# Shifted activation tiles and interleaved gate and up products in three feed forwards

### What is the reference?

```python
up = causal_dwconv(rms_norm(x, norm2_g) @ w_up, ffn_conv_w, ffn_conv_b)
gate, val = jnp.split(up, 2, axis=-1)
x = x + (jax.nn.gelu(gate) * val) @ w_down
...
def conv_ffn(xn, w_gate, conv_w, conv_b, w_up, w_down):
    S = xn.shape[1]
    g = xn @ w_gate
    gp = jnp.pad(g, ((0, 0), (CONV_WIDTH - 1, 0), (0, 0)))
    gc = conv_b + sum(conv_w[j] * gp[:, j:j + S] for j in range(CONV_WIDTH))
    h = jax.nn.gelu(gc, approximate=False) * (xn @ w_up)
    return h @ w_down
```

### What does the change do?

The four tiles that hold the activations' high and low parts become 8 elements longer, and the feed forwards read and write them from an offset: 4 elements (16 bytes) in the first, none in the second, 2 elements (8 bytes) in the third. Because each tile is 32 bytes longer, every tile allocated behind one of them also moves. In the second feed forward, in all blocks but the first, the matmuls of gate and up alternate, and so do their two banks; both chunks are waited for ahead of the first matmul.

```diff
+SHIFT = {0: 0, 1: 4, 2: 0, 3: 0, 4: 0, 5: 2}
...
-        h_high = sb("h_high", [P, DT, S], F32R)
-        h_low = sb("h_low", [P, DT, S], F32R)
-        r_high = sb("r_high", [P, RT, S], F32R)
-        r_low = sb("r_low", [P, RT, S], F32R)
+        h_high_all = sb("h_high", [P, DT * S + 8], F32R)
+        h_low_all = sb("h_low", [P, DT * S + 8], F32R)
+        r_high_all = sb("r_high", [P, RT * S + 8], F32R)
+        r_low_all = sb("r_low", [P, RT * S + 8], F32R)
+
+        def shifted(tile, n):
+
+            count = (tile.shape[1] - 8) // S
+            return tile[:, n:n + count * S].rearrange("p (k t) -> p k t", t=S)
+
+        h_high, h_low, r_high, r_low = (shifted(t, 0) for t in (h_high_all, h_low_all, r_high_all, r_low_all))
...
             def feed_forward(n, acc_use):
                 base, s0, blocks = BASE[f"ffn{n}"], FFN_STEP0[n], FFN_BLOCKS[n]
+                hh, hl, rh, rl = (shifted(t, SHIFT[2 * n + 1]) for t in (h_high_all, h_low_all, r_high_all, r_low_all))
+
+                def both_at_once(j, c, turn=0):
+                    for which in range(2):
+                        chunk_here(c + which, turn)
+                    for k in range(DT):
+                        wide = slice(k * P, (k + 1) * P)
+                        for w, h, start, stop in ((w_high, hh, k == 0, False), (w_high, hl, False, False),
+                                                  (w_low, hh, False, k == DT - 1)):
+                            for which in range(2):
+                                last = mm(bank[2 * which + j % 2][:, 0:S], w[:, (c + which) % RING, wide], h[:, k, :],
+                                          start=start, stop=stop, skip_group_check=True)
+                                if stop:
+                                    last.then_inc(chunk_used, 1)
 
                 def gate_and_up(j, c, turn=0, first=False):
+                    if n == 1 and not first:
+                        both_at_once(j, c, turn)
+                        return
...
                             last = split_product(bank[2 * which + j % 2][:, 0:S], c + which, k * P,
-                                                 h_high[:, k, :], h_low[:, k, :], k == 0, k == DT - 1)
+                                                 hh[:, k, :], hl[:, k, :], k == 0, k == DT - 1)
...
-                    row_chunk(c, r_high[:, j % 2, :], r_low[:, j % 2, :], first=first, last=last,
+                    row_chunk(c, rh[:, j % 2, :], rl[:, j % 2, :], first=first, last=last,
                               sum_next=sum_next)
```

More of the change, by code:

```diff
@@ L1022, in norm @@
                     if n < 6:
+                        hh = shifted(h_high_all, SHIFT[n])
                         for k in (2 * p, 2 * p + 1):
-                            ins = fn(h_high[:, k, :], x[:, k, :], ACT.Identity, scale=par("norm", n * DT + k, 1))
+                            ins = fn(hh[:, k, :], x[:, k, :], ACT.Identity, scale=par("norm", n * DT + k, 1))
                         ins.then_inc(h_high_ready, 1)
@@ L1089, in step @@
                     act.wait_ge(hidden_ready, k + (s0 + j + 1))
-                    fn(r_high[:, j % 2, :], hidden[:, j % 2, :], ACT.Copy).then_inc(hid_high, 1)
+                    fn(shifted(r_high_all, SHIFT[2 * n + 1])[:, j % 2, :], hidden[:, j % 2, :], ACT.Copy).then_inc(hid_high, 1)
                     if j == 0:
@@ L1392, in norm @@
                         dve.wait_ge(h_high_ready, H_N[n] + p)
+                        hh, hl = (shifted(t, SHIFT[n]) for t in (h_high_all, h_low_all))
                         for k in (2 * p - 2, 2 * p - 1):
-                            ins = v.scalar_tensor_tensor(h_low[:, k, :], x[:, k, :], par("norm", n * DT + k, 1),
-                                                         f(h_high[:, k, :]), ALU.mult, ALU.subtract)
+                            ins = v.scalar_tensor_tensor(hl[:, k, :], x[:, k, :], par("norm", n * DT + k, 1),
+                                                         f(hh[:, k, :]), ALU.mult, ALU.subtract)
                         ins.then_inc(h_low_ready, 1)
@@ L1476, in hidden_low @@
                 def hidden_low(j, k):
-                    low(r_low[:, j % 2, :], hidden[:, j % 2, :], r_high[:, j % 2, :], hid_high,
+                    rh, rl = (shifted(t, SHIFT[2 * n + 1]) for t in (r_high_all, r_low_all))
+                    low(rl[:, j % 2, :], hidden[:, j % 2, :], rh[:, j % 2, :], hid_high,
                         k + (s0 + j + 1), hid_low)
```

### What does the profiler show before the change?

The page is one execution under the profiler, slowest core; times in us unless marked ns, Lnnn a source line. Parts: engine busy times, 40 slices in busy tenths (PEclk is TensorE's granted clock), DMA queues, the critical chain, the costliest instruction groups (busy, mean ns, idle before and its releaser), DMA issues.

```text
span 1286.1 us, 25540 instructions
## 1 busy us (share of the span) xinstructions
PE 1206.1 (94%) x9657; PEld 1169.6 (91%) x9657; DVE 936.0 (73%) x1583; ACT 681.4 (53%) x1186; POOL 17.4 (1%) x14
## 2 busy tenths in 40 slices
PE   5998998998989899999899999999998899999996
PEld 5998998988989899999899899999998789999996
DVE  5787888466676788888868767766776886766775
ACT  5756764333355555555644555455454645545542
POOL 1000000000000000000000010000000100000000
PEclk9999998899999999999999999999998999999998
DMA  6674544322224465565465126565544413656660
GB/s 215 188 219 135 180 132 144 116 70 83 67 80 151 164 184 189 182 186 189 131 197 164 34 84 198 188 185 182 191 134 151 127 34 128 188 191 181 187 187 33
DMA packets 53060, 191.89 MB, mean 149 GB/s; under 512 B 6016, under 2 KB 6016, under 8 KB 52864
## 3 DMA queue, kind: packets, MB, share of 16 engines
q1 hardware_dynamic: 52704, 189.82, 47.5%
q10 hardware_dynamic: 288, 1.12, 0.2%
HBM read 189.87 MB, written 1.05 MB: 148 GB/s over the span
## 4 chain that ended last, share of the span: by engine, by line
PE 72%; DVE 14%; ACT 6%; issue 4%; DMA 3%; DVEq 0%; SPq 0%; ACTq 0%
PE bank L488 21%; PE bank L489 20%; PE bank L490 20%; DVE w_low L1356 4%; DMA w_raw<-weight_stream 3%; ACT w_high L982 2%; PE bank L582 2%; PE bank L593 1%; PE bank L605 1%; PE bank L581 1%; DVE r_low L1380 1%; PE bank L607 1%; PE bank L606 1%; DVE arena L1589 1%; PE bank L496 1%
## 5 line engine op out<-in xcount | busy, mean ns | idle before, releaser
L1356 DVE TENSOR_TENSOR w_low<-w_raw,w_high 128x1024 fp32r<-128x1024 f32 x358 | 436.7, 1224 | 194.1 <-ACT w_high L982 190.6
L982 ACT ACTIVATE w_high<-w_raw 128x1024 fp32r<-128x1024 f32 x358 | 377.2, 1059 | 354.9 <-PE bank L490 312.8
L488 PE MATMUL bank<-h_high,w_high 128*128 128x256 f32 x1824 | 522.9, 287 | 19.4 <-DVE h_low L1394 13.1
L489 PE MATMUL bank<-h_low,w_high 128*128 128x256 f32 x1824 | 514.1, 282 | 0.0
L490 PE MATMUL bank<-h_high,w_low 128*128 128x256 f32 x1824 | 513.5, 282 | 0.0
L488 PEld LDWEIGHTS bank<-h_high,w_high 128*128 128x128 f32 x1824 | 347.3, 190 | 23.3 <-issue 14.0
L489 PEld LDWEIGHTS bank<-h_low,w_high 128*128 128x128 f32 x1824 | 347.0, 190 | 0.6
L490 PEld LDWEIGHTS bank<-h_high,w_low 128*128 128x128 f32 x1824 | 346.7, 190 | 0.0
L488 PE MATMUL bank<-r_high,w_high 128*128 128x256 f32 x886 | 252.7, 285 | 19.3 <-DVE r_low L1380 10.5
L489 PE MATMUL bank<-r_low,w_high 128*128 128x256 f32 x886 | 250.0, 282 | 0.0
L490 PE MATMUL bank<-r_high,w_low 128*128 128x256 f32 x886 | 249.8, 282 | 0.0
(11 more groups left out here) (206 smaller groups left out, 1178.2 us busy)
## 6 DMA issues: line engine op xcount, KB each, us to landing
w_raw<-weight_stream SPq DMA_DIRECT2D x358, 512.0 KB, 3.6
small<-small_in ACTq DMA_DIRECT2D x1, 1065.5 KB, 8.6
x<-x_in SPq DMA_DIRECT2D x4, 256.0 KB, 5.7
out<-arena SPq DMA_DIRECT2D x4, 256.0 KB, 2.3
small<-small_in ACTq DMA_DIRECT2D x1, 30.0 KB, 4.7
```

Of the source, the lines that this page charges most:

```text
L488: mm(out_ap, wh, high, start=start, stop=False, skip_group_check=True)
L489: mm(out_ap, wh, low, start=False, stop=False, skip_group_check=True)
L982: fn(w_high[:, c % RING, :], w_raw[:, c % RAW, :], ACT.Copy).then_inc(high_ready, 1)
L1356: v.tensor_tensor(w_low[:, c % RING, :], w_raw[:, c % RAW, :], f(w_high[:, c % RING, :]), ALU.subtract).then_inc(low_ready, 1)
```

### What were the times without the change?

| what | value |
| --- | --- |
| timed runs | 1285.71, 1291.07, 1291.03 us; median 1291.03 us |
| span of the profiled execution (its own time is listed only as this span) | 1286.1 us |
| TensorE matmul busy | 1206.1 us (94%) |
| VectorE busy | 936.0 us (73%) |
| ScalarE busy | 681.4 us (53%) |
| mean granted TensorE clock | 0.976 |
| chain that ended last | PE 72%, DVE 14%, ACT 6%, issue 4%, DMA 3% |
| three lines of the split product (L488, L489, L490) in that chain | 21%, 20%, 20% |

### Did it help?

Slower: a run takes 2.2% more time than it did.

The changed kernel takes 1316.01 us (median of 4 runs, 1314.71 to 1317.93) beside 1290.72 us for the kernel before (median of 4, 1285.71 to 1291.07). The ratio is 1.0222, with a 95% interval of 1.0184 to 1.026: slower, by about 25 us. The interval lies clear of 1, but it does not settle whether the loss is more than 2%.

The account below looks back on a forecast made before the run. The prediction took the kernel's feed forwards to be bound by TensorE. It added 20 us of stands and 1 us for the last block to 1291 us, making 1312 us, and predicted 1311 us, range 1302 to 1321.

Parts of the forecast that it names:

- The lost cover: Second feed forward, blocks 2 to 21: TensorE stands about 1.0 us for r_low before each down product, 20 us in all.
- The 0.18 us for a restart: Second feed forward: estimated time for TensorE to restart after r_low ends, counted within each stand of about 1.0 us.
- The last block's longer chain: Last block of the second feed forward: its longer chain may add 1 us.
- no cost of a bank that alternation could save: Feed forward matmuls: time goes by columns, at the same pace in one bank or changing halves, so alternation saves nothing.
- I count zero for the two shifted feed forwards: First and third feed forwards: no row shows whether an operand's start address matters, so the shifts were counted as 0 us.
- The strongest way to a faster kernel: Shifted feed forwards: addresses set the pace, 3,312 matmuls each save 0.011 us, 37 us, for 1275 us; chance of faster 0.06.

Follow-up runs that it names:

- the interleaving alone: The kernel before with only the second feed forward's gate and up products interleaved, tiles as they were: 1309.55 us, ratio 1.0152 to the kernel before.
- the shifts alone: The changed kernel without the interleaved products, keeping longer tiles and shifts of 16 and 8 bytes: 1295.24 us, ratio 1.0048 to the kernel before.
- the shifts exchanged: The kernel with longer tiles and no interleaving, but 8 bytes in the first feed forward, 16 in the third, gate and up activations 8 in the second: 1296.4 us.
- the write put first: The changed kernel, but in the second feed forward VectorE writes r_low of the block before ahead of its wait for the gate: 1297.6 us, ratio 1.0083.

### Why was the prediction right, and the step that missed?

The main cause of the 25 us is a new wait of TensorE in the second feed forward. With gate and up interleaved, the gate is done only when the up product is, and VectorE does two things behind it before the next down product can start: it scales the gate, and it writes the low part of the hidden block before. With the change, a block takes 9.60 us there against 8.48 us; with that write alone moved ahead of VectorE's wait for the gate, and all the rest of the change left in place, the block went back to 8.51 us and the kernel from 1316.01 to 1297.6 us.

Point by point:

- Forecast: 1311 us (the sum gave 1312), 1302 to 1321, slower. Measured: 1316.01 us.
- The lost cover: I forecast that TensorE stands about 1.0 us ahead of a down product, because the write of the hidden block's low part no longer runs under the up product, and that this comes 20 times, 20 us. In the trace after, TensorE stands 19 times by 0.89 to 0.96 us (start to start, less the 0.118 us of a matmul: at 886.34 us, for instance, 0.96 us), 18.1 us in all. The twentieth, in block 2 (counted from 0), is no new one: TensorE had waited there before too, 2.33 us, as VectorE was still writing the low part of a weight chunk (787.55 to 788.78 us) ahead of the gate's scaling; after, it waits 2.04 us. The 0.18 us for a restart, which went into the 1.0 us, is shown by no run: from the end of the write (886.21 us) to the start of the down product (886.34 us) are 0.13 us.
- What that forecast left out: the first matmul behind each stand takes 0.23 us to the next start instead of 0.12 (886.34 to 886.57 us), 0.11 us more, 19 times, 2.1 us. One stand too many in the forecast and this term nearly cancel (18.1 + 2.1 against 20 us), and that is luck.
- The last block's longer chain: forecast 1 us. Its down product waits 1.71 us by the same measure, 0 before. The stands, the slow starts and the last wait make 18.1 + 2.1 + 1.7 = 21.9 us; with about 0.03 us a block for the longer tiles (0.6 us), this is the 22.5 us that the second feed forward takes longer from its first matmul to its last.
- I saw no cost of a bank that alternation could save: right. With the wait taken away and the two products still alternating, a block took 8.51 us, the same as with the shifts and no alternation. The equal pace of a gate chunk, which stays in one bank, and of a down chunk, which changes its bank half after every three matmuls, had pointed that way; the run shows it.
- The step that failed: "I count zero for the two shifted feed forwards", the price of the new start addresses. The zero held for 16 bytes (8.49 us a block against 8.48). With 8 bytes the third feed forward takes 8.68 us a block, and 3.28 us more from its first gate to its last. No row that I had read showed an operand at another start address, so the zero was an assumption and not a reading. With 8 bytes in the first and 16 in the third, the 8.68 us moved to the first feed forward and the third took 8.49 us, so the 8 bytes are the cause.
- The strongest way to a faster kernel, that the new addresses lift the pace of the shifted feed forwards to 0.107 us a matmul, did not come: neither shift made a block shorter (8.49 and 8.68 us against 8.48).

The new stands did not lower the clock: from 800 to 960 us the granted clock is 1.00 (2.4 GHz) with the change, as it was from 800 to 940 us before. Behind the last gate of the third feed forward the changed kernel takes 1.17 us more, and 0.95 us of that is the clock: four matmuls of the closing norm took 2.05 us at a granted clock of 0.50 (1.2 GHz), against 1.10 us at 1.00 before, each time with TensorE idle for 3.06 us ahead of them. They took 2.04 us with the interleaving alone, 2.05 us with the shifts alone, and 1.10 us with the shifts exchanged. Why the clock differs there is open.

The Trainium skill, "SBUF — State Buffer", section "Operand start alignment", asks that an fp32 operand start at a multiple of 4 bytes, and says that this is "about legality, not speed". This case agrees: both shifts are legal by that rule, and both ran. Their speed is another matter: one of them costs 2.4% of the matmul pace (8.68 against 8.48 us a block).

### What carries over to other kernels?

An engine's work between two products is free only as long as another product covers it: before reordering matmuls, look which operation of another engine runs under each of them, in that engine's own queue, and who waits for its end. Interleaving two products to alternate banks delays the first one's end by almost the length of the second (here 23 matmuls of 0.118 us); if that uncovers a chain, move the chain's independent part (here the low part of the block before) ahead of the wait in its queue. Read from the pace in hand whether there is anything to gain from the banks. Before moving an operand's start, time the new offset: here 16 bytes cost 0.01 us a block and 8 bytes cost 0.20 us.

### What did the runs show of the hardware?

- A moving operand that starts 8 bytes further slowed fp32r matmuls of 256 columns from 0.1178 to 0.1206 us; 16 bytes further changed a block of 72 matmuls by 0.01 us. In the feed forward where only the gate's and up's operand was 8 bytes further, the block grew by 0.06 us, a third of the 0.17 to 0.20 us for all three chunks. Why is open, and 4 and 12 bytes were not tried.
- Longer tiles, by which three of the four tiles of the parts begin 32, 64 and 96 bytes further in the order of allocation and the tiles behind them 128, changed a block of the second feed forward from 8.48 to 8.51 us.
- With the interleaving alone, three of the steady blocks of the second feed forward took 9.23 us and not 9.55; in the one looked at, the matmuls ran at 0.113 us and not 0.118, at the same granted clock of 1.00, behind a stand of equal length (0.81 us idle). The pace of a stretch can thus differ from one restart of the stream to the next; what chooses it is open.
- At the granted clock of 1.00, 256 columns take 0.118 us and 512 take 0.234 us in the trace before. The Trainium skill, "TensorE: Matmul & The Clock Gate", section "Wait — 56ns, not 53.3ns?", has N / 2.4 GHz and about 2.5 ns more from start to start of back-to-back matmuls at the full clock, an estimate of 0.109 and 0.216 us here. The fp32r matmuls of this kernel are slower than that, and the measurement decides: at these two sizes the excess grows with the columns (0.009 and 0.018 us), so it isn't a fixed price of each matmul.
- Between 790 and 795 us, behind a wait of TensorE in block 2 of the second feed forward, the granted clock was 0.66 before (2.17 us idle) and 0.70 with the change (1.88 us idle). With the interleaving alone (1.62 us idle) and with the write put first (1.50 us idle) it stayed at 1.00.
